# Fences, row loads and shared keys at the seams of a two-job transformer layer

### What does this kernel compute?

```python
h = _rmsnorm(x, norm1_g) * (1 + sc1) + sh1
mq, mk, mv, mo, gates, q_lat, kv_lat, k_rope = _split_cols(h @ w_in, IN_SIZES)
hm, C_new, n_new, m_new = _mlstm_bidir(mq, mk, mv, gates[..., 0], gates[..., 1], ctx_C, ctx_n, ctx_m)
hm = _rmsnorm(hm, mlstm_norm_g) * sigmoid(mo)          # per head
...                                                    # q, k, v of group B from the low-rank parts
ha = _block_attention(q, k, v)                         # 8 heads; latent: own keys and the context's
x = x + g1 * (concat([hm, ha]) @ w_out)
h2 = _rmsnorm(x, norm2_g) * (1 + sc2) + sh2
x = x + g2 * (square(relu(h2 @ w_mlp_up)) @ w_mlp_down)
```

```python
h = num / max(abs(den), exp(-m_t))                     # num: inside the chunk, plus q @ C weighted
C_new = decay * C + (w * k)^T v ;  n_new = decay * n + (w * k)^T 1
```

### What does the change do?

1. The fence is gone from all engines; in its place each engine waits for the events of the attention whose buffers it takes over: the last E of ACT, the last pv of PE, hma 6 and 7 of DVE, ada2, the last st.
2. The weighted keys of the units that are not full are computed on DVE; the first two of them inside the attention, ahead of its last head. POOL keeps those of full units.
3. The second direction is joined in the division: four scalar_tensor_tensor of 128 x 128, one for each head, compute O times 1/den plus hsum into hsum. htmp and POOL's sum are removed.
4. The states of the context's chains 2 to 7 move to memory that neither the MLP weights nor h2T take. The load of w_up waits for no state store any more; the turn to h2T waits for those of chains 0 and 1.
5. The store of the last state (7) is issued after the eight loads of xmid.
6. The context rows 4 and 5 are loaded ahead of the stores of ys, and rows 6 and 7 at the start of the context's projection.
7. A turn goes in two halves: the first where the whole one stood (behind lat of the third tile), the second behind kv and mo of the fourth tile and ahead of the latent product of the third. In group 0 of job S the halves of turn 1 stay together.

```diff
@@ layout of memory
-        J.Cst = two("Cst", [128, 4, 129], F32, NCH)
+        J.Cst = two("Cst", [128, 4, 129], F32, 2)
+        if not isS:
+
+            at = B.at
+            B.at = jobs[0].out_end
+            J.Cst = J.Cst + [N("Cst%d" % ci, [128, 4, 129], F32) for ci in range(2, NCH)]
...
@@ in_order
+                if g + 1 < NG and tt == 3:
+                    yield "turn", (g + 1, 1)
                 if ti:
                     yield "latent", ti - 1
                 if is_own(ti):
                     yield "sig", ti
                 yield "lat", ti
                 if g + 1 < NG and tt == 2:
-                    yield "turn", g + 1
+                    yield "turn", (g + 1, 0)
...
@@ every engine
-            fence(q, ji + 1)
...
@@ tensor_mlstm
+        q.wait_ge(*at_act.of(j, "E", 8 * len(head_items(J)) - 1))
...
+            q.wait_ge(*at_dve.of(j, "hma", 7 if J.isS else 6))
...
+            q.wait_ge(*at_dve.of(j, "hma", 7))
+            if J.isS:
+                q.wait_ge(*ada_dve.of("ada2", 7, 1))
...
-            q.wait_ge(*ml_pool.of(j, "kw", u))
+            q.wait_ge(*(ml_pool if x.full else ml_dve).of(j, "kw", u))
...
@@ scalar_mlstm
+        q.wait_ge(*at_pe.of(j, "pv", 8 * len(head_items(J)) - 1))
...
+                q.wait_ge(*at_dve.of(j, "hma", 7))
...
-            q.wait_ge(*ml_pool.of(j, "hsum", x.tile))
+            q.wait_ge(*ml_dve.of(j, "h", x.u))
...
@@ vector_attend
+        def early(u):
+
+            q.wait_ge(*at_pe.of(j, "st", 8 * NI - 1))
+            vector_weighted(q, J, J.units[u])
...
+            work += [(8 * NI - 1, early, (u,)) for u in range(2)]
...
@@ vector_mlstm
+    def vector_weighted(q, J, x):
+
+        dve, j = nc.vector, J.s
+        q.wait_ge(*ml_pe.of(j, "U", x.u - 2))
+        dve.tensor_tensor(out=J.kw[x.u % 2][:].rearrange("p (h c) -> p h c", h=4), in0=J.ktok[:, x.tile, :].rearrange("p (h c) -> p h c", h=4), in1=J.TS[:, 1, x.row:x.row + 4].unsqueeze(2).to_broadcast([128, 4, 128]), op=ALU.mult).then_inc(*ml_dve(j, "kw", x.u))
...
+        q.wait_ge(*at_pe.of(j, "pv", 8 * len(head_items(J)) - 1))
...
             if not x.full:
+                if u >= 2:
+                    vector_weighted(q, J, x)
                 return
...
-                out = J.hsum[:, x.tile, :] if x.first else J.htmp[x.e % 2][:]
...
+                else:
+
+                    for h in range(4):
+                        both = J.hsum[:, x.tile, h * 128:(h + 1) * 128]
+                        dve.scalar_tensor_tensor(out=both, in0=O4[:, h // 2, h % 2, 0:128], scalar=J.dn[k][:, 4 + h:5 + h], in1=both, op0=ALU.mult, op1=ALU.add).then_inc(*ml_dve(j, "h", u))
...
@@ vector_out
             if not J.isS:
-                q.wait_ge(*o_st.of(len(J.chains) - 1, "n"))
+                q.wait_ge(*o_st01.of(1, "n"))
...
@@ gpsimd_mlstm
-
+        q.wait_ge(*at_act.of(j, "E", 8 * len(head_items(J)) - 1))
+        q.wait_ge(*at_pe.of(j, "pv", 8 * len(head_items(J)) - 1))
         pool.dma_start(out=J.wo[:], in_=w_out.rearrange("(c p) n -> p c n", p=128)).then_inc(*l_wo(j))
...
+            if not x.full:
+                return
...
-                pool.tensor_tensor(out=J.hsum[:, x.tile, :], in0=J.hsum[:, x.tile, :], in1=J.htmp[k][:], op=ALU.add).then_inc(*ml_pool(j, "hsum", x.tile))
...
@@ gpsimd_out
-        if not J.isS:
-            q.wait_ge(*o_st.of(len(J.chains) - 1, "n"))
         load_up(q, J, 0)
...
@@ sync_in
+        if not J.isS:
+            sync_norm(q, J, 6)
+            sync_norm(q, J, 7)
         for what, i in in_order(J):
-            if what == "norm" and (J.isS or i >= 4):
+            if what == "norm" and J.isS:
...
@@ sync_mlstm
+            for ci in range(7):
+                sync_state(q, J, ci)
+
+    def sync_state(q, J, ci):
+
+        sp, (d, si, _, _), o = nc.sync, J.chains[ci], o_st01 if ci < 2 else o_st
+        q.wait_ge(*ml_dve.of(J.s, "C", J.last_of[ci]))
+        sp.dma_start(out=o_C[si, d].rearrange("h k v -> k h v"), in_=J.Cst[ci][:, :, 0:128]).then_inc(*o(ci, "C"))
+        sp.dma_start(out=o_n[si, d].rearrange("h k -> k h"), in_=J.Cst[ci][:, :, 128], allow_slow_non_contiguous=True).then_inc(*o(ci, "n"))
...
@@ sync_out
+        if not J.isS:
+            sync_state(q, J, 7)
         if J.isS:
 
             q.wait_ge(*up_pe.of(J.s, "up", 2, 1, 7))
-            for ti in range(4):
+            for ti in range(6):
                 sync_norm(q, jobs[1], ti)
```

More of the change, by code:

```diff
@@ L548, in tensor_in, with turn @@
         pe, j = nc.tensor, J.s
-        def turn(g):
-            for k in range(4):
+        def turn(g, half):
+            for k in (2 * half, 2 * half + 1):
                 pt, freed = trs.take((j, "hT", g, k), in_dve, j, "hT", g, 2 * k + 1)
@@ L1242, in vector_in, with turn @@
         dve, j = nc.vector, J.s
-        def turn(g):
+        def turn(g, half):
             q.wait_ge(*in_pe.of(j, "lat", (g - 2) * 4 + 3))
-            for c in range(8):
+            for c in range(4 * half, 4 * half + 4):
                 q.wait_ge(*in_pe.of(j, "hT", g, c // 2))
@@ L1498, in main @@
                 q.wait_ge(*ml_dve.of(j, "rd", u))
-                if x.last:
-                    q.wait_ge(*ml_pool.of(j, "hsum", J.units[J.ends[x.e - 2]].tile if x.e >= 2 else -1))
-                out = J.hsum[:, x.tile, :] if x.first else J.htmp[x.e % 2][:]
-                dve.tensor_tensor(out=out.rearrange("p (b h c) -> p b h c", b=2, h=2), in0=O4[:, :, :, 0:128], in1=dn[:, 1].unsqueeze(3).to_broadcast([128, 2, 2, 128]), op=ALU.mult).then_inc(*ml_dve(j, "h", u))
+                if x.first:
+                    dve.tensor_tensor(out=J.hsum[:, x.tile, :].rearrange("p (b h c) -> p b h c", b=2, h=2), in0=O4[:, :, :, 0:128], in1=dn[:, 1].unsqueeze(3).to_broadcast([128, 2, 2, 128]), op=ALU.mult).then_inc(*ml_dve(j, "h", u))
+                else:
+                    for h in range(4):
+                        both = J.hsum[:, x.tile, h * 128:(h + 1) * 128]
+                        dve.scalar_tensor_tensor(out=both, in0=O4[:, h // 2, h % 2, 0:128], scalar=J.dn[k][:, 4 + h:5 + h], in1=both, op0=ALU.mult, op1=ALU.add).then_inc(*ml_dve(j, "h", u))
             C = J.Cst[x.ci][:].rearrange("p (b h) c -> p b (h c)", b=2)
@@ L1869, in sync_mlstm @@
                 sp.dma_start(out=o_m[:, d, :].unsqueeze(0), in_=m).then_inc(*o_st("m", d))
-            for ci, (d, si, tiles, full) in enumerate(J.chains):
-                q.wait_ge(*ml_dve.of(j, "C", J.last_of[ci]))
-                sp.dma_start(out=o_C[si, d].rearrange("h k v -> k h v"), in_=J.Cst[ci][:, :, 0:128]).then_inc(*o_st(ci, "C"))
-                sp.dma_start(out=o_n[si, d].rearrange("h k -> k h"), in_=J.Cst[ci][:, :, 128], allow_slow_non_contiguous=True).then_inc(*o_st(ci, "n"))
+            for ci in range(7):
[5 more added lines that the diff above has]
+        sp.dma_start(out=o_n[si, d].rearrange("h k -> k h"), in_=J.Cst[ci][:, :, 128], allow_slow_non_contiguous=True).then_inc(*o(ci, "n"))
     def sync_out(q, J):
```

29 lines of the change are left out of this document (12 added, 17 removed).

### Where does the old version spend its time?

How to read it: one execution, slowest core, us unless ns; L and a number is a source line. 1 busy time by engine, 2 the same in 40 slices (tenths; PEclk the granted TensorE clock), 3 DMA queues, 4 the chain that set the end, 5 groups by cost and what they waited for, 6 DMA issues and landing times.

```text
span 1396.5 us, 18571 instructions; the slowest of 8 cores (1371.0 to 1396.5 us)
## 1 busy us (share of the span) xinstructions
PE 1130.6 (81%) x6232; PEld 562.3 (40%) x6232; DVE 581.0 (42%) x954; ACT 587.7 (42%) x1098; POOL 417.0 (30%) x355
## 2 busy tenths in 40 slices
PE   0487879668999677779999987796548578999998
PEld 0233434333444355334444443343326334444443
DVE  1113332673445369653332332225467844333232
ACT  2053453678999634331202212456675322121120
POOL 2010111330000268723252441111206651415225
PEclk9987778889999889899999999898769789999999
DMA  9980130024444120791618594000004999171502
GB/s 167 169 144 31 45 106 0 1 45 61 61 61 61 23 39 1 176 164 23 97 33 143 64 217 116 21 18 5 14 0 69 52 169 167 29 121 27 95 1 121
DMA packets 67568, 103.30 MB, mean 74 GB/s; under 512 B 12116, under 2 KB 38228, under 8 KB 67476
## 3 DMA queue, kind: packets, MB, share of 16 engines
q0 software_dynamic: 41696, 64.02, 31.1%
q1 hardware_dynamic: 25780, 38.10, 11.7%
HBM read 152.94 MB, written 11.68 MB: 118 GB/s over the span
## 4 chain that ended last, share of the span: by engine, by line
PE 60%; DVE 10%; ACT 10%; issue 7%; DMA 7%; POOL 4%; another core or an unknown queue 1%; SPq 0%; DVEq 0%; ACTq 0%; POOLq 0%
PE pbig_p L924 15%; PE psm_p L912 15%; PE pbig_p L584 6%; PE pbig_h L734 4%; PE pbig_h L760 4%; PE pbig_p L603 4%; DMA wi_S<-w_in 3%; PE pbig_p L887 3%; DMA xt_P<-xp 2%; PE psm_p L570 2%; ACT junk L960 1%; ACT Eb_S L1104 1%; PE pbig_p L593 1%; DMA xmid_P<-xp 1%; DVE rcpb_P L1371 1%
## 5 line engine op out<-in xcount | busy, mean ns | idle before, releaser
L1104 ACT ACTIVATE Eb_S<-pbig_h,ssk_S 128x1024 bf16<-128x1024 f32 x144 | 150.6, 1132 | 8.2 <-PE pbig_h L734 8.2
L1782 POOL TENSOR_TENSOR xmid_S<-xmid_S,tmpy_S 128x1024 f32<-128x1024 f32 x32 | 75.1, 2348 | 151.4 <-DVE tmpy_S L1571 151.4
L1782 POOL TENSOR_TENSOR xmid_P<-xmid_P,tmpy_P 128x1024 f32<-128x1024 f32 x32 | 75.0, 2344 | 151.2 <-DVE tmpy_P L1571 151.2
L912 PE MATMUL psm_p<-h2T_P,wu_P 128*128 128x512 bf16 x512 | 113.2, 383 | 3.0 <-ACT rl_P L1200 3.0
L912 PE MATMUL psm_p<-h2T_S,wu_S 128*128 128x512 bf16 x512 | 112.9, 382 | 3.0 <-ACT rl_S L1200 3.0
L924 PE MATMUL pbig_p<-wd_S,ub_S 128*128 128x512 bf16 x512 | 111.6, 379 | 3.8 <-DVE tmpy_S L1571 3.8
L924 PE MATMUL pbig_p<-wd_P,ub_P 128*128 128x512 bf16 x512 | 111.4, 379 | 0.0
L1200 ACT ACTIVATE rl_P<-psm_p 128x512 bf16<-128x512 f32 x64 | 38.1, 597 | 159.1 <-PE psm_p L912 159.1
L1200 ACT ACTIVATE rl_S<-psm_p 128x512 bf16<-128x512 f32 x64 | 38.0, 597 | 153.4 <-PE psm_p L912 152.1
L760 PE MATMUL pbig_h<-Eb_S,V_S 128*128 128x512 bf16 x288 | 88.3, 383 | 4.6 <-DVE ocp_S L1368 4.3
L734 PE MATMUL pbig_h<-QT_S,KT_S 96*128 96x512 bf16 x288 | 87.2, 385 | 3.6 <-ACT ssk_S L1082 2.9
(11 more groups left out here) (425 smaller groups left out, 2067.0 us busy)
## 6 DMA issues: line engine op xcount, KB each, us to landing
xt_S<-xs SPq DMA_DIRECT2D x16, 512.0 KB, 5.7
wabb_S<-w_ada POOLq DMA_DIRECT2D x8, 1024.0 KB, 10.7
wu_S<-w_up POOLq DMA_DIRECT2D x4, 2048.0 KB, 22.6
wd_S<-w_dn POOLq DMA_DIRECT2D x4, 2048.0 KB, 31.5
wu_P<-w_up POOLq DMA_DIRECT2D x4, 2048.0 KB, 23.8
wd_P<-w_dn POOLq DMA_DIRECT2D x4, 2048.0 KB, 31.4
waba_S<-w_ada POOLq DMA_DIRECT2D x4, 1024.0 KB, 26.0
xmid_S<-xs SPq DMA_DIRECT2D x8, 512.0 KB, 10.6
```

Source lines behind the costliest of these rows:

```text
L912: mm = pe.matmul(ps[:, :], lhsT=J.wu[qq % 2][:, c, fb * 128:(fb + 1) * 128], rhs=J.h2T[:, c, g * 512:(g + 1) * 512], start=c == 0, stop=c ...
L1104: act.activation(out=J.Eb[n % 3][:], in_=where[(j, "st", n)][:, :], func=AF.Exp, scale=J.ssk[:, i, h:h + 1]).then_inc(*at_act(j, "E", n))
L1782: pool.tensor_tensor(out=J.xmid[:, ti, :], in0=J.xmid[:, ti, :], in1=J.tmpy[ti % 2][:], op=ALU.add).then_inc(*up_pool(j, "xmid", qq, ti))
```

### What were the times without the change?

| what | before |
|---|---|
| three timed runs, us | 1386.89, 1391.9, 1393.98 (median 1391.9) |
| the profiled execution, its time | 1397.6 us |
| its span on the slowest core (2) | 1396.5 us |
| span of the other cores | 1371.0 to 1388.7 us |
| mean granted clock of TensorE by core | 0.903 to 0.924 of full speed |
| busy: PE, DVE, ACT, POOL | 1130.6, 581.0, 587.7, 417.0 us |
| DMA | 103.30 MB in 67568 packets |

### What was expected?

No one engine bounds the kernel: PE has 60% of the chain, and the MLP is closed to this change. Terms -7 - 19 - 6 + 0 = -32 from 1397.6 give 1365.6, as a median 1360; range 1345 to 1376.

### Faster or slower?

New time over old: 0.9723, so faster.

| | before | after |
|---|---|---|
| timed runs, median us | 1392.94 (4 runs, 1386.89 to 1394.79) | 1353.62 (4 runs, 1346.84 to 1359.01) |
| ratio after to before | | 0.9723, 95% interval 0.9668 to 0.9777 |
| profiled execution, spans by core, us | 1371.0 to 1396.5 | 1341.2 to 1358.0 |

The forecast was 1360 in a range of 1345 to 1376; the kernel became 2.8% faster, 39 us by the medians, where the sum said 32.

A forecast was written before the change was run, and what follows sets the result against it.

The forecast's parts named there:

- Turns in halves: Latent projection: half a turn moves behind kv and mo, so PE works while DVE evacuates; -7 us, bounds -5.5 and -8.
- Context rows: Context projection: rows loaded ahead of the ys stores end ACT's load waits and most PE waits; -19 us, -14 to -22.
- The wait did not move to ACT: Rival, context projection: ACT's order or the evacuation becomes late instead; -8 in place of -19, 1371 us; chance 12%.
- Fence and keys: Latent mLSTM: first state update right behind DVE's last attention product, -3.6 us; no weighing between decays, -4.2 at unit 4.
- the lock: DVE products with two SBUF inputs contend with POOL: 0.76 us for each of nine keys would cost 6.8 us.
- Directions joined: End of the latent mLSTM: four small DVE products replace one, POOL's sum goes, hm falls towards 0.69; -2 us taken.
- counted at nothing: Context mLSTM: its 5 us saved count only by what the first state store moves, inside the bounds.
- State stores, xmid and wu: Context tail: xmid behind one state store fewer, -8, against wu's early load, up to +6; 0 us taken.
- wu is free: Rival, context tail: wu fits into the stores' gaps, tail -8, median 1352 us, 43 us to first xmid add; chance 20%.
- Seven states, not eight: Context tail: xmid's loads lie behind seven state stores at 6.1 us a state, landing at 1122.5, -8 us.
- Every packet of wu ahead of xmid: Rival, context tail: wu pushes xmid out fully, +6 us, 1366, 53 to 57 us to first xmid add; chance 15%.
- The rival on the clock: Both MLP stretches: granted PE clock falls from 0.99 to 0.87, +51 us, median 1411; chance 4%.

### Why was the prediction right, and where it wasn't?

*Turns in halves, -7*: measured -6.8, and -9.5 in the experiment with halves alone. The added wait is there, 1.4 us at one turn (0.72 and 0.65) and 0.84 at the other, more than the 0.8 that was allowed. The text had named a new wait of PE for hT at the latents as a sign of being wrong; it came and was too short to matter, since the idle time and the slow products that went were worth more.

*Context rows, -19*: -18.0, of which 13 are the rows and 4 the half turn, as divided in the text. The wait did not move to ACT; 1.92 us for the copy of v are what stays, the wait that the text named as the next.

*Fence and keys, -4.2 at unit 4*: -4.3 there (15.2 to 10.9 us behind the last attention product) and -4.6 at the tenth update. By the two experiments that undo them the fence is 3.0 of it and the keys 0.7 at unit 4, 2.3 and 1.0 to 1.8 at the tenth. The text counted the keys wrongly: eight units are not full, so that six keys, not seven, are left to DVE's step loop, and the lock could have cost eight times its price, not nine. The price was smaller as well: POOL's 1.05 became 1.36 beside a DVE product of 0.68 (473.74 to 474.42, POOL's from 473.97), so POOL lost 0.31 of the 0.45 in which they overlap, far below the 6 us that the text allowed. The Trainium skill, "SBUF — State Buffer", Who interferes with whom, says that a DVE instruction with two SBUF inputs contends with a GpSimd instruction that reads SBUF; the trace agrees.

*Directions joined, -2*: mis-sized. The four products are 0.26 us apart, not 0.22 (1.13 for four, the fourth included), and hm fell to 0.68 as said; a last unit went from 5.04 to 4.84, so the latent job got some 0.3 us in units 16 to 23 and 0.3 at the end.

*Behind the context's attention, 0*: this is where the forecast failed, and it is most of the 5 us between -32 and -37. From the last attention product to the end the kernel gained 4.6 us, where nothing was counted.

Of that the *mLSTM, "counted at nothing"*, brings 2.1. The text was right that the stores set the end: in both kernels the first xmid add waits for its row. It was also right that an earlier mLSTM counts only by what it moves the first store, but then gave that no number. The first store follows the last attention product by 29.6 us instead of 31.7, and this shift arrives: with the fence put back the first store came 2.6 us later, and from there to the first xmid add it took as long as without it (43.2 and 43.6). Of the "some 3" at the end of this mLSTM only 0.8 came.

*State stores, xmid and wu, 0*: two effects of opposite sign, -6.8 from the first store to the first xmid add and +3.2 from there to the end, so that the total came out near the forecast is partly luck. The first store to the first xmid add is the 43 us that the text gave for "wu is free". xmid's loads are issued 28.3 us behind the first store instead of 33.5, since the last state's store no longer stands ahead of them, and from there to the landing they take as long as before (14.2 and 15.0). "Seven states, not eight" can have made this; but with wu held, seven took as long as eight, and no run here shows why. "Every packet of wu ahead of xmid" is not what most cores show: there wu, issued in time, moved nothing until the stores were nearly through. It did come on two cores, one of the changed kernel and one with state 7 stored late, where xmid's loads were issued behind wu: 58.6 and 68.4 us from the first store to the first xmid add, above the 53 to 57 that were priced. Each was the slowest core of its execution and set its time.

What the text did not see at all is "nothing but the end of the program waits for" state 7's store: the weights of the MLP go beside it. Behind xmid it ran beside wd, delayed its landing by 12 to 15 us, and gave back 0.3 to 6.6 us by core in the first execution (3.3 by the median), but 0.3 by the median in the second. The Trainium skill, "DMA: Bandwidth & Descriptors", Queues, rings and completion order, has an engine take packets in turn from its queues. The trace agrees where both have work: in the packet records of core 2, from 1117 to 1120, 76 packets of the weights went beside 76 of 4 bytes, at 0.55 us each, and from 1129 on, nearly without small ones, at 0.23; on the slow core with state 7 stored late it was 300 beside 300.

The rival on the clock did not come: the granted clock of the latent job's MLP was 0.98 to 0.99 by core in both kernels, and it took 229.8 us (230.9).

### What carries over to other kernels?

A transfer that nothing waits for still has a price, that of what runs beside it: put scattered stores where no load is due, and look for it in the landing times of the loads. A load that is freed of a wait may be issued ahead of one that is needed sooner; where two queues carry them, look at every core for the order of issue, since the slowest sets the time. A stage that ends in a transfer isn't free of the work ahead of it, if that work also issues the transfer; follow the queue back to its first issue before counting a gain at nothing. A fence between stages makes all engines wait for the slowest to drain (here 2.3 us at the tenth update); named waits let the next stage's first loads and products start beneath the last product.

### What did the runs show of the hardware?

Small scattered writes slow the reads of the same core far beyond their own packet time. Without the 4-byte pieces xmid's first row landed 3.6 to 6.0 us after its issue, with them 13 to 17. In the packet records of core 3 of the changed kernel, 21 reads of xmid (4 KB) went in the 6 us from 1072 to 1078, at 1.5 and 0.4 us by the mean of each half, and 25 of wu (2 KB) at 1.7 and 1.3, though the core had hardly a small packet left to send (4 in that time); from 1078 on the reads of xmid took 0.20. Without the 4-byte pieces, on core 3 too, they took 0.32 in the first 3 us and 0.20 to 0.22 after that. Whether it is the core's own writes behind its engines or those of the other cores wasn't tried.

Where a 4-byte write and a bulk read of another queue both wait, they went one for one: 300 of each in 9 us on core 6 with state 7 stored late. A 4-byte packet took 0.02 us there, but for each a 2 KB packet of 0.3 to 0.6 went, by the means of 2 us, and the first read of xmid came only when these pieces were nearly through.

The spread between cores goes with it: 41 to 58 us from the first store to xmid's landing in one execution of the changed kernel (58 is the core on which wu went first), 31.7 to 35.1 with the stores moved away. The first load on POOL's queue moved its first packet 6.5 to 11.3 us after its issue in the changed kernel (1068.47 and 1079.79 on core 2), and 4.2 to 5.1 where the stores had been moved away (1067.07 and 1072.08 on core 7). In the kernel before, where it was issued after the stores, it was 4.6 to 11.4, so that delay isn't the stores' alone.
